# A dilated projection cut into seven tiles instead of nine

## The diff under test

The 3456 columns of the dilated projection are cut into six tiles of 512 columns and one of 384. Each tile has up to three runs of columns in the weight matrix (`DIL_CUTS`: first column, runs, step between runs, columns of a run), and each run is a load of its own. The first five tiles hold queries and keys (the fifth also 256 columns of values), as parts of 128 columns that are turned into one buffer `dil_qkT`, in the order of the columns. The last tile, of 384 columns, comes in pieces of 3, 3 and 2 channel blocks. The queries are no longer scaled when they are copied; the operation that adds the mask has the scale. There are three pieces of weights fewer, and the pair 7 takes two pieces as the others do. The buffer of the dilated outputs has its two first indices changed about.

```diff
@@ -35,6 +35,8 @@
 DIFF0 = DIL0 + DIL_G * 3 * DIL_H * HD
 MLA_SCALE = float(QK_M) ** -0.5
 SCALE = float(HD) ** -0.5
+DIL_STAGED = 5
+DIL_CUTS = ((0, 1, 0, 512), (512, 2, 640, 256), (1408, 1, 0, 512), (2304, 1, 0, 512), (2816, 1, 0, 512), (768, 2, 1152, 256), (1024, 3, 1152, 128))
 MASKED = -(2.0 ** 100)
 
 NB = 4
@@ -60,8 +62,9 @@
 
     pieces += [("diff", 1, 0, 4, 512), ("uq", 0, 0, 3, 384), ("diff", 1, 4, 4, 512), ("uq", 1, 0, 3, 384)]
     pieces += [("diff", 2, 0, 4, 512), ("ukv", 0, 0, 2, 512), ("diff", 2, 4, 4, 512), ("ukv", 1, 0, 2, 512)]
-    for c in range(9):
-        pieces += [("dil", c, k, 4, 384) for k in (0, 4)]
+    for c in range(6):
+        pieces += [("dil", c, k, 4, 512) for k in (0, 4)]
+    pieces += [("dil", 6, 0, 3, 384), ("dil", 6, 3, 3, 384), ("dil", 6, 6, 2, 384)]
     for c in range(6):
         pieces += [("gate", c, k, 4, 512) for k in (0, 4)]
     pieces += [("bmla", 0, 0, 4, 512), ("bmla", 1, 0, 4, 512), ("bdiff", 0, 0, 4, 512)]
@@ -89,7 +92,7 @@
 def staged_by(n):
 
     kind, c, k0, nk, _ = PIECES[n]
-    if kind in ("uq", "ukv") or (k0 + nk == 8 and ((kind == "diff" and c < 2) or (kind == "dil" and c % 3 < 2))):
+    if kind in ("uq", "ukv") or (k0 + nk == 8 and ((kind == "diff" and c < 2) or (kind == "dil" and c < DIL_STAGED))):
         return 2
     return 0
 
@@ -147,11 +150,10 @@
         s.append(("soft", p))
         w()
         s.append(("norm", p))
-        for _ in range(3 if p == 7 else 1):
-            if p in (10, 11):
-                s.append(("td", p - 10))
-            turn_staged(1)
-            w()
+        if p in (10, 11):
+            s.append(("td", p - 10))
+        turn_staged(1)
+        w()
         if p == 9:
             s.append(("heads",))
     assert not waiting
@@ -181,6 +183,16 @@
 assert all(x[0] == "tq" for x in T_ORDER[:N_EARLY])
 
 
+def runs_of(n):
+
+    return DIL_CUTS[PIECES[n][1]][1] if PIECES[n][0] == "dil" else 1
+
+
+def runs_to(n):
+
+    return sum(runs_of(m) for m in range(n % RING, n + 1, RING))
+
+
 def plan_tiles():
 
     tiles, first = [], {}
@@ -250,7 +262,7 @@
 
 
 STAGED = [n for n, (kind, c, h, t) in ((n, TILES[n]) for n in DONE_ORDER)
-          if kind in ("uq", "ukv") or (kind == "diff" and c < 2) or (kind == "dil" and c % 3 < 2)]
+          if kind in ("uq", "ukv") or (kind == "diff" and c < 2) or (kind == "dil" and c < DIL_STAGED)]
 STAGE_OF = {n: s for s, n in enumerate(STAGED)}
 NSTAGE = len(STAGED)
 SRING = 4
@@ -330,8 +342,7 @@
             v_mla = sb("v_mla", [P, NT, MLA_H, MLA_V], scope=one)
             v_diff = sb("v_diff", [P, NT, 512], scope=one)
             sb("pad_gates", [P, 640], scope=one)
-            dil_qT = sb("dil_qT", [P, 3, DIL_G, SEQ], scope=one)
-            dil_kT = sb("dil_kT", [P, 3, DIL_G, SEQ], scope=one)
+            dil_qkT = sb("dil_qkT", [P, DIL_G * 6, SEQ], scope=one)
             v_dil = sb("v_dil", [P, NT, DIL_G, 384], scope=one)
             stage = sb("stage", [P, SRING, 512], scope=one)
             probs = sb("probs", [P, 2, 512], scope=one)
@@ -442,10 +453,10 @@
 
         tokens = a["x"][0].rearrange("(j t h) d -> h j t d", t=NT, h=2)
 
-        def weight_source(l, kind, c, k0, nk, cols):
+        def weight_source(l, kind, c, k0, nk, cols, run=0):
 
             if kind in ("mla", "diff", "dil", "gate"):
-                c0 = {"mla": MLA0 + 336 * c, "diff": DIFF0 + 512 * c, "dil": DIL0 + 384 * c, "gate": 512 * c}[kind]
+                c0 = {"mla": MLA0 + 336 * c, "diff": DIFF0 + 512 * c, "dil": DIL0 + DIL_CUTS[c][0] if kind == "dil" else 0, "gate": 512 * c}[kind]
                 src = a["w_in"]
             elif kind == "uq":
                 src, c0 = a["mla_w_uq"], 384 * c
@@ -460,6 +471,9 @@
             else:
                 src, c0, k0 = a["w_down"], 0, 2 * c
             view = src.rearrange("l (k p) n -> l p k n", p=P)
+            if kind == "dil":
+                _, _, step, cols = DIL_CUTS[c]
+                c0 += run * step
             return view[l, :, k0:k0 + nk, c0:c0 + cols]
 
         def cut(buf, n):
@@ -545,7 +559,12 @@
                                      a["ffn_conv"].rearrange("l t (c p) -> c (l t) p", p=P)).then_inc(parameters_landed, 16)
 
                     sp.sem_inc(slot_claimed, 1)
-                    sp.dma_start(cut(raw, n), weight_source(l, *piece)).then_inc(raw_landed[n % RING], 16)
+                    for r in range(runs_of(n)):
+                        into = cut(raw, n)
+                        if piece[0] == "dil":
+                            width = DIL_CUTS[piece[1]][3]
+                            into = into[:, :, r * width:(r + 1) * width]
+                        sp.dma_start(into, weight_source(l, *piece, run=r)).then_inc(raw_landed[n % RING], 16)
             store_rows(sp, 0)
             sp.wait_ge(out_landed, 16 * 4 * 2)
 
@@ -657,7 +676,8 @@
                     elif kind == "diff":
                         rope(st.rearrange("p (h w) -> p h w", h=8), 8, 0, 8, t).then_inc(roped, 1)
                     else:
-                        rope(st[:, 0:384].rearrange("p (h w) -> p h w", h=6), 6, 0, 8, t).then_inc(roped, 1)
+                        heads = 8 if c < 4 else 4
+                        rope(st[:, 0:heads * HD].rearrange("p (h w) -> p h w", h=heads), heads, 0, 8, t).then_inc(roped, 1)
 
                 pool.wait_ge(head_means, l + 1)
                 nc.gpsimd.tensor_tensor(inverse_roots[:, 0:8], mean_eps[:, 0:8], minus_half[:].broadcast_to([P, 8]), ALU.pow).then_inc(head_roots, 1)
@@ -694,7 +714,7 @@
             def split_hi(l, n):
 
                 nk, cols = PIECES[n][3:5]
-                act.wait_ge(raw_landed[n % RING], (l * (NPIECE // RING) + (n // RING + 1)) * 16)
+                act.wait_ge(raw_landed[n % RING], (l * runs_to(NPIECE - RING + n % RING) + runs_to(n)) * 16)
 
                 act.wait_ge(piece_used, l * NPIECE + (n + 1))
                 nc.scalar.activation(w_hi[:, n % RING, 0:nk * cols], raw[:, n % RING, 0:nk * cols], ACT.Copy).then_inc(hi_done, 1)
@@ -715,9 +735,10 @@
                     dst = stage[:, s % SRING, :]
                     if kind == "uq":
                         last = nc.scalar.activation(dst[:, 0:384], src[:, 0:384], ACT.Copy)
-                    elif kind == "dil":
-                        last = nc.scalar.activation(dst[:, 0:384], src[:, 0:384], ACT.Copy, scale=rstd)
-                    elif kind == "diff":
+                    elif kind == "dil" and c == 4:
+                        nc.scalar.activation(dst[:, 0:256], src[:, 0:256], ACT.Copy, scale=rstd)
+                        last = nc.scalar.activation(v_dil[:, t, 2, 0:256], src[:, 256:512], ACT.Copy, scale=rstd)
+                    elif kind in ("dil", "diff"):
                         last = nc.scalar.activation(dst, src[:], ACT.Copy, scale=rstd)
                     else:
                         kv = src[:].rearrange("p (h w) -> p h w", h=4)
@@ -728,7 +749,9 @@
                 elif kind == "diff":
                     last = nc.scalar.activation(v_diff[:, t, :], src[:], ACT.Copy, scale=rstd)
                 elif kind == "dil":
-                    last = nc.scalar.activation(v_dil[:, t, c // 3, :], src[:, 0:384], ACT.Copy, scale=rstd)
+                    groups, v0, v1 = (2, 0, 256) if c == 5 else (3, 256, 384)
+                    last = nc.scalar.activation(v_dil[:, t, 0:groups, v0:v1], src[:, 0:groups * (v1 - v0)].rearrange("p (g v) -> p g v", g=groups),
+                                                ACT.Copy, scale=rstd)
                 else:
 
                     last = nc.scalar.activation(gates[:, t, 512 * c:512 * c + 512], src[:], ACT.Tanh, scale=half_rstd[:, t:t + 1])
@@ -752,9 +775,9 @@
                         nc.scalar.activation(dst, T_BANK[:].rearrange("p (h q) -> p h q", h=4), ACT.Copy,
                                              scale=SCALE if c == 0 else 1.0).then_inc(t_emptied, 1)
                     else:
-                        dst = (dil_qT if c % 3 == 0 else dil_kT)[:, :, c // 3, rows]
-                        nc.scalar.activation(dst, T_BANK[:, 0:384].rearrange("p (h q) -> p h q", h=3), ACT.Copy,
-                                             scale=SCALE if c % 3 == 0 else 1.0).then_inc(t_emptied, 1)
+                        parts = 4 if c < 4 else 2
+                        nc.scalar.activation(dil_qkT[:, 4 * c:4 * c + parts, rows],
+                                             T_BANK[:, 0:parts * P].rearrange("p (h q) -> p h q", h=parts), ACT.Copy).then_inc(t_emptied, 1)
                 elif what == "tp":
                     if i < 16:
                         g, qt, part = i // 2, i % 2, 0
@@ -926,7 +949,7 @@
                             if g < 4:
                                 nc.scalar.activation(mla_oT[:, g, 0, :], O_BANK[:, 0:SEQ], ACT.Copy).then_inc(o_hi, 1)
                             else:
-                                nc.scalar.activation(dil_oT[:, g - 8, 0, :], O_BANK[:, 0:SEQ], ACT.Copy).then_inc(o_hi, 1)
```

(13 more changed lines are left out.)

## What the kernel has to compute

```python
def dilated_mixer(dil_in, cos_p, sin_p):
    B, S, _ = dil_in.shape
    qkv = dil_in.reshape(B, S, DIL_GROUPS, 3, DIL_HEADS, HEAD_DIM)     # 3 groups x (q, k, v) x 6 heads x 64
    for g, (window, dil) in enumerate(DIL_CONFIGS):
        q = apply_rope(qkv[:, :, g, 0], cos_p, sin_p)
        k = apply_rope(qkv[:, :, g, 1], cos_p, sin_p)
        v = qkv[:, :, g, 2]
        ...
        o, lse = banded_attention(to_sub(q), to_sub(k), to_sub(v), radius, HEAD_DIM ** -0.5)
        ...
    alpha = jax.nn.softmax(jnp.stack(lses, axis=0), axis=0)
    o = jnp.sum(alpha[..., None] * jnp.stack(outs, axis=0).astype(jnp.float32), axis=0)
    return o.astype(dil_in.dtype).reshape(B, S, DIL_OUT)

# in each layer
merged = g_mla * (o_mla @ w_branch_mla[l]) + g_dil * (o_dil @ w_branch_dil[l]) + g_diff * (o_diff @ w_branch_diff[l])
x = x + rms_norm(merged @ w_out[l], attn_post_norm[l])
```

## Baseline

| | before |
|---|---|
| time, median of 3 | 1029.82 us (1029.73 to 1029.85) |
| the profiled execution, its time / its span | 1029.86 us / 1028.1 us |
| TensorE matmul busy (PE) | 1013.2 us, 99% |
| TensorE weight load busy (PEld) | 908.7 us, 88% |
| VectorE busy (DVE) | 680.5 us, 66% |
| ScalarE busy (ACT) | 587.8 us, 57% |
| GpSimd busy (POOL) | 131.9 us, 13% |
| mean granted TensorE clock | 0.999 |
| weights from the input projection, 384 columns wide | 36 loads of 768 KB, 4.3 us from issue to landing |
| the same, 512 columns wide | 36 loads of 1024 KB, 5.0 us |

### Profiler output for the unedited kernel

How to read it: one execution, slowest core, us unless ns; L and a number is a source line. 1 busy time by engine, 2 the same in 40 slices (tenths; PEclk the granted TensorE clock), 3 DMA queues, 4 the chain that set the end, 5 groups by cost and what they waited for, 6 DMA issues and landing times.

```text
span 1028.1 us, 15935 instructions
## 1 busy us (share of the span) xinstructions
PE 1013.2 (99%) x6244; PEld 908.7 (88%) x6244; DVE 680.5 (66%) x932; ACT 587.8 (57%) x859; POOL 131.9 (13%) x257
## 2 busy tenths in 40 slices
PE   8999999999999999999999999999999999999997
PEld 7889999888888999999888899998888889999996
DVE  5635566655596887878865355666555869787877
ACT  5657666565446654555575666565653457455553
POOL 3353124000002000000024321230000020000000
PEclk9999999999999999999999999999999999999999
DMA  8555445454444555565564544465344645546551
GB/s 253 184 172 158 123 136 172 162 165 164 144 147 160 202 169 203 168 201 173 166 195 155 173 124 126 150 207 164 124 139 168 205 144 166 204 169 201 174 195 41
DMA packets 109038, 170.79 MB, mean 166 GB/s; under 512 B 3377, under 2 KB 72804, under 8 KB 108964
## 3 DMA queue, kind: packets, MB, share of 16 engines
q1 hardware_dynamic: 107676, 166.88, 50.0%
q10 hardware_dynamic: 1208, 2.63, 0.7%
q0 software_dynamic: 80, 0.26, 0.1%
HBM read 168.72 MB, written 1.05 MB: 165 GB/s over the span
## 4 chain that ended last, share of the span: by engine, by line
PE 96%; DVE 1%; ACT 1%; issue 1%; DVEq 0%; POOL 0%; POOLq 0%; ACTq 0%
PE bank L1418 28%; PE bank L1420 28%; PE bank L1419 28%; PE bank L1781 2%; PE bank L1682 1%; PE bank L1703 1%; PE bank L1774 1%; PE bank L1691 1%; PE bank L1719 1%; PE bank L1726 1%; PE bank L1771 1%; PE bank L1733 1%; PE bank L1739 1%; PE bank L1397 0%; DVE x_rows L1233 0%
## 5 line engine op out<-in xcount | busy, mean ns | idle before, releaser
L1053 DVE TENSOR_TENSOR w_lo<-w_raw,w_hi 128x2048 fp32r<-128x2048 f32 (+3 forms) x174 | 364.3, 2095 | 161.1 <-ACT w_hi L700 161.0
L700 ACT ACTIVATE w_hi<-w_raw 128x2048 fp32r<-128x2048 f32 (+3 forms) x174 | 304.7, 1752 | 50.6 <-PE bank L1420 48.9
L1418 PE MATMUL bank<-w_hi,hT_lo 128*128 128x512 f32 (+2 forms) x700 | 258.3, 369 | 2.1 <-DVE hT_lo L1127 1.3
L1420 PE MATMUL bank<-w_hi,hT_hi 128*128 128x512 f32 (+2 forms) x700 | 252.9, 361 | 0.0
L1419 PE MATMUL bank<-w_lo,hT_hi 128*128 128x512 f32 (+2 forms) x700 | 252.6, 361 | 0.0
L1418 PE MATMUL bank<-hT_hi,w_lo 128*128 128x256 f32 x704 | 199.4, 283 | 0.7 <-DVE hT_lo L1080 0.7
L1420 PE MATMUL bank<-hT_hi,w_hi 128*128 128x256 f32 x704 | 199.2, 283 | 0.0
L1419 PE MATMUL bank<-hT_lo,w_hi 128*128 128x256 f32 x704 | 199.2, 283 | 0.0
L1418 PEld LDWEIGHTS bank<-w_hi,hT_lo 128*128 128x128 f32 x700 | 131.5, 188 | 18.3 <-issue 3.5
L1420 PEld LDWEIGHTS bank<-w_hi,hT_hi 128*128 128x128 f32 x700 | 131.4, 188 | 14.0
L1419 PEld LDWEIGHTS bank<-w_lo,hT_hi 128*128 128x128 f32 x700 | 131.7, 188 | 13.0
(11 more groups left out here) (215 smaller groups left out, 1250.9 us busy)
## 6 DMA issues: line engine op xcount, KB each, us to landing
w_raw<-in_w_up_dram SPq DMA_DIRECT2D x44, 1024.0 KB, 4.9
w_raw<-in_w_in_dram SPq DMA_DIRECT2D x36, 1024.0 KB, 5.0
w_raw<-in_w_in_dram SPq DMA_DIRECT2D x36, 768.0 KB, 4.3
w_raw<-in_w_down_dram SPq DMA_DIRECT2D x22, 1024.0 KB, 4.8
w_raw<-in_w_out_dram SPq DMA_DIRECT2D x8, 1024.0 KB, 4.9
w_raw<-in_w_in_dram SPq DMA_DIRECT2D x8, 672.0 KB, 4.1
w_raw<-in_w_branch_mla_dram SPq DMA_DIRECT2D x4, 1024.0 KB, 4.9
w_raw<-in_w_branch_diff_dram SPq DMA_DIRECT2D x4, 1024.0 KB, 5.0
```

What stands on the lines that cost most here:

```text
L700: nc.scalar.activation(w_hi[:, n % RING, 0:nk * cols], raw[:, n % RING, 0:nk * cols], ACT.Copy).then_inc(hi_done, 1)
L1053: V.tensor_tensor(w_lo[:, n % RING, s], raw[:, n % RING, s], w_hi[:, n % RING, s].bitcast(F32), ALU.subtract).then_inc(lo_done, 1)
L1418: PE.matmul(dst, lhs[1], rhs_hi, start=start, stop=False)
L1420: return PE.matmul(dst, lhs[0], rhs_hi, start=False, stop=stop)
```

## Timing with the edit

The edit hardly moved the run time (+0.28%).

| | before | after |
|---|---|---|
| time, median of 9 | 1029.82 us | 1032.77 us (1032.61 to 1033.09) |
| ratio | | 1.0028, 95% interval 1.0020 to 1.0036 |
| the profiled execution, its time / its span | 1029.86 / 1028.1 us | 1032.81 / 1031.0 us |
| TensorE matmul busy | 1013.2 us | 1011.4 us |
| VectorE busy | 680.5 us | 678.6 us |

What follows compares the result with a forecast made beforehand. The prediction took TensorE to set the pace, so its work and new waits count. Its terms, -3.1 - 0.4 + 2.0 + 0.2 = -1.3 us, gave 1028.5 us, range 1026.0 to 1031.2 us.

Steps and rivals of the forecast that it cites:

- What bounds the kernel: Between 100 and 125 us TensorE is busy for all 25.00 us; less work for ScalarE and VectorE gives nothing.
- The wide matmuls: Dilated projection: 288 wide and 48 narrow matmuls replace 432 narrow ones, 1.6 us a layer less, -3.1 us in all.
- Two groups of turns fewer: Turned parts stay 36 a layer; two fewer groups save perhaps 0.2 us a layer, -0.4 us in all.
- The wait for the dilated outputs: Last product falls right before the first dilated branch piece; TensorE stands about 1.0 us a layer, +2.0 us in all.
- The short pieces: At the projection's end, 3.1, 3.1 and 2.1 us, less time for splitting next weights and softmax: +0.2 us in all.
- strongest way to a slower kernel: Late splits, normalisation or loads hold TensorE 2 us or more a layer: about 1032.5 us; slower by over 0.2%: 0.17.
- The loads in rows of 128 columns: Loads of splits and normalisation behind the short pieces might come too late, holding TensorE 2 us or more a layer.

## Review

### Why the prediction was wrong

The main cause of the measured outcome: the change put two new waits on TensorE, about 2.5 us a layer, and the wide tiles, with the turns of their queries and keys, gave back only about 1.1 us a layer. Of the two waits the prediction had foreseen one, and had allowed almost nothing for the other. With both waits taken out by an order of steps alone, the changed kernel took 1027.92 us instead of 1032.77, and the kernel before 1029.74.

- **What bounds the kernel.** The prediction said that TensorE sets the pace and that less work for ScalarE and VectorE gives nothing. Right for the stretch it was read from: between 100 and 125 us TensorE is busy for all 25.00 us after as before, and the table of stretches holds no gain from the 5.4 us less on ScalarE and 1.9 us less on VectorE. Not right around pair 7, where TensorE stood for 1.27 of the 10 us from 180 to 190 us while the other two worked through their queues.
- **The wide matmuls, -3.1 us forecast.** Right in kind, a little too large: it counted steps alone. Matmuls start every 0.1745 us with 384 columns and every 0.227 us with 512, and the input projection took 1.30 us less a layer by the two traces, 2.6 us in all. The Trainium skill, page "TensorE: Matmul & The Clock Gate", section "Back-to-back issue gap", has an isolated gap of N / 2.4 + 2.5 ns for one matmul of N columns at the full clock. As an estimate from it, the steps would be 162.5 and 215.8 ns, and the change would be worth 0.24 us a layer. The trace does not agree: the granted clock is 1.00 in these stretches and the starts lie 12 ns further apart at either width; the measurement decides.
- **Where the gain of the wide matmuls comes from.** By the two measured steps a column costs (227.3 - 174.5) / 128 = 0.41 ns and a matmul 16 ns beside its columns; 96 matmuls fewer a layer are 1.5 us by that, of which 1.3 us were measured. The missing 0.25 us lies outside the steps: the stretches of the input projection took 2.5 us a layer beyond their steps before and 2.8 us after. No run isolates it.
- **Two groups of turns fewer, -0.4 us forecast.** Wrong in sign. The 36 parts took 3.63 us in groups of three and 3.88 us in groups of four and two: +0.25 us a layer, +0.5 us in all. What stands behind a group counts: right ahead of weights a group of three took 0.25 us and one of four 0.35, right ahead of products with values 0.33 to 0.42 and 0.53, and 18 of the 36 parts now stand ahead of products, where 15 did. No run isolates this.
- **The wait for the dilated outputs, +2.0 us forecast.** Right. The dilated products with the wait behind them took 6.72 us instead of 5.66, +1.06 us a layer. In the kernel before, with nothing altered but one piece moved ahead of the last product, the time rose by 1.98 us; in the changed kernel, with a piece put behind the product again, it fell by 1.87 us.
- **The short pieces, +0.2 us forecast in all.** This is the step that failed. The prediction allowed 0.2 us for the shorter time that they leave for splits and softmax, and kept a loss of 2 us or more a layer, about 1032.5 us, as its strongest way to a slower kernel. Measured were 1.43 us a layer, 2.9 us in all, at one of the 14 pairs of attention steps, pair 7: TensorE waited there to turn probabilities that VectorE had not yet normalised. That the time lies near 1032.5 us is partly luck, since this wait is smaller than 2 us, and the wide matmuls and the turns together were worth 1.4 us less than forecast. Before, this pair had four pieces of weights, 17 us, between its scores and its turn; after, it has two, of 12 and 24 matmuls, 7.7 us. VectorE and ScalarE need longer than that, since they run their own queues in order: pair 7's norm stood behind a split of 2.29 us, and this behind ScalarE's high part of 1.92 us. With the norm put ahead of the split, and nothing else altered, the time fell to 1029.88 us. The Trainium skill, page "TensorE: Matmul & The Clock Gate", section "Architectural detail: the array is 16× 32×32, not 1× 128×128", says that ScalarE and VectorE are strict first-in first-out queues. The trace agrees: the exponentials were done at 182.9 us, and until 184.8 us VectorE stood idle, with the norm waiting behind a split that could not start.
- **The loads in rows of 128 columns**, the other half of that way to a slower kernel, played no part that the runs show: they are the same in the changed kernel that took 1027.92 us, and ScalarE waited for a load only twice, 1.0 us in all, against twice and 1.7 us before, each time ahead of a layer's first scores.

The terms as measured, in all: -2.6 + 0.5 + 2.1 + 2.9 and 0.1 of small ones give +3.0 us, and the medians differ by 2.95. With 2.9 in place of 0.2 for the short pieces the prediction's sum would have been 1031.2 us; the wide matmuls (0.5 us less gain) and the turns (0.9 us) make up most of the rest.

One expectation made later failed in an instructive way. With the shortest of the three pieces first, so that TensorE had 1.0 us more of work between pair 7's scores and its turn, the kernel was expected at 1031.0 us and took 1034.12. The wait had been read as a lack of work on TensorE behind the scores. It is the end of a chain of 12.4 us that runs from one norm to the next on VectorE and ScalarE; the reordering started this chain 0.71 us later, counted from the layer's first scores, and the turn came 0.70 us later.

### What to carry to other kernels

When a tiling changes the number of pieces that are laced with other work, cost each place where a result is read soon after it is made, also those far from the change: here a branch piece that came to stand right behind the last product cost 1 us a layer. Between two results of a helper engine, add up that engine's own queue in order, from one result to the next, with what it waits for from other engines; compare this with the work that the main engine has in the same interval, and do not judge by busy shares (66% and 56% here). If the chain is the longer one, take the operations out of it that the result does not need. Moving work of the main engine into the interval from just ahead of it does not bring the result forward: here 1.0 us moved so, and the kernel became 1.35 us slower, because the splits moved with it. Helpers that work ahead meet full pieces while the main engine is at short ones, so cost the queue with the pieces that stand in it.

### What the runs showed of the hardware that was not expected

What a group of turned parts costs depends on its neighbours as well: from its start to the next start, a group of three took 0.24 to 0.25 us ahead of weights and 0.33 to 0.42 us ahead of products with values, a group of four 0.35 and 0.53 us. The 36 parts of a layer took 0.25 us more in ten groups than in twelve. And a wait of TensorE for another engine's result can stand under "issue": the 0.99 us ahead of the first matmul on the dilated outputs had no releaser in the profile, though it ended 0.11 us after VectorE had written the operand.
